# Convolution phase of a two-layer decoder: norm sums two groups behind, mean subtracted by GpSimd, another order of the steps

## What was changed

The sums of the norm stand two groups behind the convolution instead of one, with two buffers for the squares instead of one. The mean is subtracted by GpSimd, and VectorE keeps the multiplication. Three blocks of products (six p1 steps) stand at and between the steps of the first norm, and no convolution does; after it, 16 convolutions follow with the remaining products among the first twelve. The tail's sums ("lsT") stand one block earlier, behind block 8; its norm ("lnT") stands behind block 9 as before.

```diff
-    lns = [("lst", 0)] + [("ln", 0, j) for j in range(16)]
-    for B in range(19):
+    for B in range(10):
         h, c = B // KC, B % KC
-        conv = [("z", 0, 2 * (B - 2)), ("z", 0, 2 * (B - 2) + 1)] if 2 <= B < 10 else [("z", 1, 2 * (B - 11)), ("z", 1, 2 * (B - 11) + 1)] if B >= 11 else []
...
         for i in range(2):
-            if B < 16:
-                steps += [("p1", c, 2 * h + i)]
             if B == 0 and i == 1:
-                steps = steps[:-1] + left + steps[-1:]
-            steps += [("ls",) + x for x in pending]
-            pending = [x[1:] for x in conv[i:i + 1]]
-            if B == 10:
-                steps += lns[:1 + 4] if i == 0 else lns[5:9]
-            elif B == 11:
-                steps += lns[9:13] if i == 0 else lns[13:17]
-            steps += conv[i:i + 1]
+                steps += left
+            steps.append(("p1", c, 2 * h + i))
+            if len(pending) == 2:
+                steps.append(("ls",) + pending.pop(0))
+            if B >= 2:
+                pending.append((0, 2 * (B - 2) + i))
+                steps.append(("z",) + pending[-1])
         if h == 0:
             steps += [("p1T", c), ("sconv", c)]
         order += spread(steps, extra)
-        if B == 9:
-            order += [("lsT",), ("lnT",)]
+        order += [("lsT",)] * (B == 8) + [("lnT",)] * (B == 9)
+    order += [("p1", 2, 2)] + [("ls",) + x for x in pending] + [("lst", 0), ("ln", 0, 0)]
+    order += spread([("p1", 2, 3)] + [("p1", c, 2 + i) for c in (3, 4) for i in range(2)], [("ln", 0, j) for j in range(1, 16)])
+    steps, pending = [], []
+    for j in range(16):
+        if j % 2 == 0 and j < 12:
+            steps.append(("p1", 5 + j // 4, 2 + j // 2 % 2))
+        if len(pending) == 2:
+            steps.append(("ls",) + pending.pop(0))
+        pending.append((1, j))
+        steps.append(("z", 1, j))
+    order += spread(steps, bias[16:])
+    order.append(("ls",) + pending.pop(0))
...
-                for x, t, ready in ((0, zb[i % 2], zb_done), (256, zq, zq_done)):
+                for x, t, ready in ((0, zb[i % 2], zb_done), (256, zq[i % 2], zq_done)):
...
                 act.activation(zb[i % 2][:], z, AF.Copy).then_inc(*zb_done.tick((h, j)))
-                if i >= 1:
-                    act.wait_ge(*ln_full.at(zb_in_order[i - 1]))
-                act.activation(zq[:], z, AF.Square).then_inc(*zq_done.tick((h, j)))
+                act.activation(zq[i % 2][:], z, AF.Square).then_inc(*zq_done.tick((h, j)))
...
                 z = zf[:, 2 * j:2 * j + 2, :]
-                dve.tensor_tensor(z, z, mean[:].unsqueeze(1).broadcast_to([128, 2, 256]), ALU.subtract).then_inc(*ln_dve.tick((h, "sub", j)))
-                dve.wait_ge(*ln_dve.at((h, "sub", j)))
+                dve.wait_ge(*ln_sub.at((h, j)))
                 if j == 0:
                     dve.wait_ge(*ln_act.at((h, "rstd")))
                 dve.tensor_tensor(z, z, rln[:].unsqueeze(1).broadcast_to([128, 2, 256]), ALU.mult).then_inc(*ln_dve.tick((h, j)))
...
+            def subtract_mean(h, j):
+                z = zf[:, 2 * j:2 * j + 2, :]
+                if j == 0:
+                    pool.wait_ge(*ln_dve.at((h, "mean")))
+                    pool.wait_ge(*zq_done.at((h, 15)))
+                pool.tensor_tensor(z, z, mean[:].unsqueeze(1).broadcast_to([128, 2, 256]), ALU.subtract).then_inc(*ln_sub.tick((h, j)))
+
...
+                elif step[0] == "ln":
+                    subtract_mean(step[1], step[2])
```

More of the change, by code:

```diff
@@ L236, in conv_order @@
     bias = [("bias", p, f) for p in range(4) for f in range(KC)]
-    lns = [("lst", 0)] + [("ln", 0, j) for j in range(16)]
-    for B in range(19):
+    for B in range(10):
         h, c = B // KC, B % KC
-        conv = [("z", 0, 2 * (B - 2)), ("z", 0, 2 * (B - 2) + 1)] if 2 <= B < 10 else [("z", 1, 2 * (B - 11)), ("z", 1, 2 * (B - 11) + 1)] if B >= 11 else []
         extra = side[B * n_side:(B + 1) * n_side] if B < 6 else []
-        if 2 <= B < 10:
+        if B >= 2:
             extra = extra + bias[2 * B - 4:2 * B - 2]
-        elif 13 <= B < 17:
-            extra = extra + bias[16 + 4 * (B - 13):20 + 4 * (B - 13)]
         steps = []
         for i in range(2):
-            if B < 16:
-                steps += [("p1", c, 2 * h + i)]
             if B == 0 and i == 1:
-                steps = steps[:-1] + left + steps[-1:]
-            steps += [("ls",) + x for x in pending]
-            pending = [x[1:] for x in conv[i:i + 1]]
-            if B == 10:
-                steps += lns[:1 + 4] if i == 0 else lns[5:9]
-            elif B == 11:
-                steps += lns[9:13] if i == 0 else lns[13:17]
-            steps += conv[i:i + 1]
+                steps += left
+            steps.append(("p1", c, 2 * h + i))
+            if len(pending) == 2:
+                steps.append(("ls",) + pending.pop(0))
+            if B >= 2:
+                pending.append((0, 2 * (B - 2) + i))
+                steps.append(("z",) + pending[-1])
         if h == 0:
@@ L466, in emit @@
     convst = hi.alloc("convst", [128, KC, 32], F32)
+    m_end = hi.mark()
     afin = pers.alloc("afin", [128, KC], F32)
@@ L500, in emit @@
     rlnT = hi.alloc("rlnT", [128, NS], F32)
+    zq = [hi.alloc("zq1", [128, 2, 256], BF16)]
+    assert hi.off <= m_wd + 2 * NJ * 256
+    hi.off = m_end
     carry = hi.alloc("carry", [128, KC, 4, 8], BF16)
     gflag = hi.alloc("gflag", [128, 32], F32)
-    assert hi.off <= m_wd + 2 * NJ * 256
     hi.off = m_sqr
     zb = [hi.alloc(f"zb{i}", [128, 2, 256], BF16) for i in range(2)]
-    zq = hi.alloc("zq", [128, 2, 256], BF16)
+    zq.insert(0, hi.alloc("zq0", [128, 2, 256], BF16))
     ssm = gsb
@@ L631, in emit @@
                                                                steps("chunk_mul"), steps("chunk_aff"))
-        ln_read = steps("ln_read")
+        ln_read, ln_sub = steps("ln_read"), steps("ln_sub")
         sq_sum = steps("sq_sum")
```

## The computation

```python
def layer_norm(x, g, b):
    xf = x.astype(jnp.float32)
    mu = jnp.mean(xf, axis=-1, keepdims=True)
    var = jnp.mean(jnp.square(xf - mu), axis=-1, keepdims=True)
    return ((xf - mu) * lax.rsqrt(var + EPS)).astype(x.dtype) * g + b

def conformer_conv(h, w_pw1, b_pw1, w_dw, b_dw, ln_g, ln_b, w_pw2, b_pw2, buf):
    a, gate = jnp.split(h @ w_pw1 + b_pw1, 2, axis=-1)
    u = a * jax.nn.sigmoid(gate)
    ...
    z = lax.conv_general_dilated(ext, w_dw[:, None, :].astype(u.dtype), window_strides=(1,), padding='VALID',
                                 dimension_numbers=('NWC', 'WIO', 'NWC'), feature_group_count=d) + b_dw
    z = jax.nn.silu(layer_norm(z, ln_g, ln_b))
    return z @ w_pw2 + b_pw2, ext[:, -(CONV_WIDTH - 1):]
```

## Baseline

| | |
|---|---|
| time, median of 3 runs (lowest to highest) | 2535.29 us (2533.02 to 2540.76) |
| the profiled execution's own time | 2526.62 us |
| its span on the slowest core, core 6 | 2525.1 us |
| spans of the cores | 2505.0 to 2525.1 us |
| TensorE busy | 2217.9 us, 88% |
| ScalarE / VectorE / GpSimd busy | 982.7 / 907.7 / 709.1 us |
| 1655 to 1795 us: TensorE busy, granted clock | 116.46 of 140 us, 0.89 |
| 1795 to 1830 us | 11.61 of 35 us, 0.64 |
| 1830 to 1940 us | 82.46 of 110 us, 0.87 |
| 1940 to 1990 us | 34.28 of 50 us, 0.82 |

### One profiled run, no edit

The page is one execution under the profiler, slowest core; times in us unless marked ns, Lnnn a source line. Parts: engine busy times, 40 slices in busy tenths (PEclk is TensorE's granted clock), DMA queues, the critical chain, the costliest instruction groups (busy, mean ns, idle before and its releaser), DMA issues.

```text
span 2525.1 us, 50559 instructions; the slowest of 8 cores (2505.0 to 2525.1 us)
## 1 busy us (share of the span) xinstructions
PE 2217.9 (88%) x18299; PEld 1280.3 (51%) x18299; DVE 907.7 (36%) x1411; ACT 982.7 (39%) x2078; POOL 709.1 (28%) x862
## 2 busy tenths in 40 slices
PE   1569989999999999589999999978578699999996
PEld 1247666667777667434444444445244244444443
DVE  2813333333443443453221221255534532212222
ACT  1845444444545545344211332253634443212211
POOL 0003443434344443500112111446355001121102
PEclk9779999999999999799999999989789799999998
DMA  9665878774544544642673563455335135725733
GB/s 170 180 101 103 139 120 137 118 134 79 96 86 83 99 77 94 140 100 38 80 102 58 67 86 54 70 79 80 55 55 81 31 51 67 108 51 92 117 67 103
DMA packets 283761, 230.41 MB, mean 91 GB/s; under 512 B 57600, under 2 KB 258816, under 8 KB 283520
## 3 DMA queue, kind: packets, MB, share of 16 engines
q0 software_dynamic: 190816, 151.36, 43.0%
q1 hardware_dynamic: 92704, 75.81, 10.3%
HBM read 336.88 MB, written 33.02 MB: 146 GB/s over the span
## 4 chain that ended last, share of the span: by engine, by line
PE 69%; DMA 10%; ACT 6%; SPq 5%; DVE 5%; issue 4%; POOL 1%; ACTq 0%; DVEq 0%; POOLq 0%
PE ps_b L939 24%; PE ps_b L962 12%; PE ps_b L756 9%; PE ps_b L725 8%; PE ps_b L711 5%; SPq L2109 3%; DMA vout<-vst 2%; DMA Kx<-ckT 2%; SPq L2101 2%; PE ps_b L1006 2%; ACT hT L1114 2%; PE ps_b L804 1%; PE ps_b L778 1%; DMA xstage<-xT 1%; DMA Vx<-cv 1%
## 5 line engine op out<-in xcount | busy, mean ns | idle before, releaser
L939 PE MATMUL ps_b<-hF,wg 128*128 128x512 bf16 x1408 | 332.5, 379 | 1.9 <-ACT hF L1307 1.8
L939 PE MATMUL ps_b<-hF,wu 128*128 128x512 bf16 x1408 | 332.6, 379 | 0.0
L962 PE MATMUL ps_b<-aT,wd 128*128 128x512 bf16 x1408 | 307.1, 379 | 0.2 <-DMA wd<-w_down 0.2
L756 PE MATMUL ps_b<-wq,hT 128*128 128x128 bf16 x4416 | 289.0, 225 | 6.1 <-ACT Vb L1165 3.3
L1649 DVE TENSOR_TENSOR aT<-gsb,ps_b 128x512 bf16<-128x512 f32 x176 | 120.9, 687 | 453.3 <-PE ps_b L939 425.4
L725 PE MATMUL ps_b<-hT,wq 128*128 128x512 bf16 (+2 forms) x1216 | 277.7, 374 | 3.3 <-ACT hT L1114 3.3
L1507 DVE TENSOR_TENSOR Pb<-Pf,Eb 128x512 bf16<-128x512 f32 x192 | 135.8, 707 | 402.1 <-ACT Pf L1177 315.8
L756 PEld LDWEIGHTS ps_b<-wq,hT 128*128 128x128 bf16 x4416 | 273.3, 126 | 6.8 <-issue 6.5
L1325 ACT ACTIVATE gsb<-ps_b 128x512 f32<-128x512 f32 x176 | 105.0, 597 | 373.4 <-PE ps_b L939 373.3
L1928 POOL DMA_DIRECT2D wg<-w_gate x44 | 39.0, 886 | 675.7 <-PE ps_b L939 436.1
L939 PEld LDWEIGHTS ps_b<-hF,wu 128*128 128x128 bf16 x1408 | 137.8, 98 | 166.1
(11 more groups left out here) (214 smaller groups left out, 2986.7 us busy)
## 6 DMA issues: line engine op xcount, KB each, us to landing
wst<-w_mod POOLq DMA_DIRECT2D x24, 1024.0 KB, 16.9
wg<-w_gate POOLq DMA_DIRECT2D x44, 512.0 KB, 5.8
wu<-w_up POOLq DMA_DIRECT2D x44, 512.0 KB, 8.0
wd<-w_down POOLq DMA_DIRECT2D x32, 704.0 KB, 7.3
wq<-wqkv POOLq DMA_DIRECT2D x24, 768.0 KB, 8.5
xstage<-xT SPq DMA_DIRECT2D x16, 1024.0 KB, 8.7
Kx<-ckT POOLq DMA_DIRECT2D x96, 128.0 KB, 3.6
Vx<-cv POOLq DMA_DIRECT2D x96, 128.0 KB, 4.3
```

Source lines behind the costliest of these rows:

```text
L756: ins = pe.matmul(ps[:, qi * 128:(qi + 1) * 128], hT[:, k, tlo:tlo + 127 * r + 1:r], wq[b][:, k, 256:384], start=(k == 0), stop=(k == KC - 1))
L939: ins = pe.matmul(ps[:], wt[:, k, j % 2 * 128:j % 2 * 128 + 128], hcols(hF, p)[:, k, :], start=(k == 0), stop=(k == KC - 1))
L962: ins = pe.matmul(ps[:], wd[q % 2][:, j, :], aT[:, j, p % 2 * 512:p % 2 * 512 + 512], start=(j == 0), stop=(j == NJ - 1))
```

## Measured

The kernel needs nearly the same time, 0.31% less.

The changed kernel takes 2523.3 us (median of all 16 executions), and the ratio to the kernel before is 0.9969 with a 95% interval of 0.9956 to 0.9982: about 8 us faster, where 30 were forecast. In some executions of every kernel one die ran at a lower granted clock; they are left out of all ratios and averages. The 2535.29 us given for the kernel before is the median of its first three executions, and the ratio rests on more of them. The profiled execution took 2523.37 us, its span on the slowest core, core 0, is 2521.7 us.

What follows compares the result with a forecast made beforehand. No single engine was taken to bound the convolution phase; SyncE's queue of copies set the pace from the first norm. Terms 12 + 13 + 4.5 + 3 + 1 - 3, about 30 us, gave 2505 us, range 2489 to 2524.

Steps and rivals of the forecast that it cites:

- the copies on SyncE's queue set the pace: Convolution phase from the first norm onward: the queue's transposing copies set the pace, ten blocks almost without a gap until 1905 us.
- the product blocks put ahead: First norm: product blocks ahead let SyncE's queue start at about 1795 instead of 1807 us, 12 us.
- GpSimd's subtractions: First norm: 16 subtractions on GpSimd at an estimated 1.2 us each, in the stretch where 3 us are taken off.
- closer groups at the end: Behind the queue's end: last groups follow at GpSimd's pace, some 13 us; last convolution ends near 1910 instead of 1935 us.
- the sample tail's earlier sums: Sample tail: sums placed earlier take away a TensorE wait of 4.5 us.
- The first half: First half of the convolution phase: should give perhaps 3 us.
- The second norm: Second norm: gains about 1 us, its 64 copies needing 42 us of the queue whoever subtracts.
- Table loads: First norm: Sigmoid and SiLU alternate five times at 1.28 us a switch; 3 us taken off.
- The way to a slower end: First norm: TensorE's bank waits through gate, SiLUs and GpSimd; norm 30 us longer, queue starves, about 2545 us; slower: chance 0.04.

## Afterwards

### Why the prediction was wrong

The forecast was 2505 us, 30 us faster; measured were 2523.3 us and a ratio of 0.9969, some 8 us. The cause of what was gained: the sums two groups behind. In the kernel before with that alone, the convolution phase took 385.7 us instead of 404.4 and the ratio was 0.9937 (0.9913 to 0.9961). The rest of the change, the order around the first norm and GpSimd's subtraction, brought nothing on top: with all of it the phase took 391.1 us, partly because the queue of copies started later and not earlier. Point by point:

- That the copies on SyncE's queue set the pace from the first norm on, with ten blocks back to back, was right. From the queue's start to the last copies forward it took 104.2 to 105.9 us (medians) in all seven kernels.
- That the product blocks put ahead let the queue start 12 us earlier is the step that failed. Behind the first norm's mean the queue started after 16.1 us, against 13.9 before. Which of the ten blocks goes first made no difference to the full queue; its start counts. The order put one norm step ahead of the product that completes block 10, so the first copies wait for the mean, the deviation, one multiplication, one SiLU, a table load, the sigmoid and the gate. The forecast read them as ready at once, 2 us behind the mean.
- GpSimd's subtractions were put at 1.2 us each. Their length in the first norm was right (1.26 us median on the profiled core), their effect on VectorE was left out. The one multiplication on the path took 6.58 us instead of 0.69 beside a run of six subtractions. With VectorE subtracting in the same order it took 0.69 us, and the queue started 10.2 us behind the mean: the hold is the 5.9 us between 16.1 and 10.2. That leaves 3.7 us over the 13.9 of before, and not 12, and even these are no merit of the product blocks. The kernel before had a hold of its own there: on every core one VectorE operation of the first four groups took 4.34 to 4.54 us instead of 0.69 beside one of GpSimd's diagonal operations of 4.1 to 4.5 us, which the new order, with no convolution in the norm, does not have there. With VectorE subtracting and four norm steps ahead of all further products the queue started at 10.2 us as well. By the Trainium skill, "SBUF — State Buffer", section "Who interferes with whom", a VectorE instruction with two SBUF inputs contends with a GpSimd instruction that reads SBUF, the ports that they share are an exclusive lock, and the order of issue decides who is blocked. The hold of before agrees (the diagonal operation started first and VectorE's ended 0.54 us behind it on the profiled core), and the changed kernel's agrees in direction; but there it lasted for about five subtractions and not for one.
- That closer groups at the end give 13 us was right in mechanism and near in size. From the last copies forward to the last convolution it took 11.9 us instead of 23.0, and 12.1 us with the sums two behind alone. Waits are the smaller part of it: from the last copies forward to the second mean TensorE waited 6.8 us before and 3.9 after (mean over the cores), while its busy time fell from 19.1 to 11.9 us (median). Fewer groups were left (on the profiled core four convolutions started behind the start of the last copy before, two after), and the granted clock there was 0.77 before, 0.89 after and 0.98 with the sums alone (medians); how much is the clock's was not isolated. The forecast also took the queue's end as 1905 us, from a row cut off there; the queue was busy until 1912.9.
- That the sample tail's earlier sums take away 4.5 us was wrong. The sums moved and their wait moved with them, 4.5 us on all cores before and 4.5 to 4.7 us after: VectorE's copy and ScalarE's squares, which they read, are issued in the same step of the list and moved too.
- The first half was to give 3 us. The stretch to the first mean fell by 5.4 us, from 140.4 to 135.0. Over the five kernels with this same first half its medians were 133.9 to 139.4 us, 136.8 on average, so 3.6 us is a fairer figure, and it has to cover the 4.5 us of the tail too. That it is so little has a reason in the waits. TensorE waited 19.3 us in this stretch for ScalarE's copies (mean over the cores); with the sums two behind these waits are gone, but 14.3 us before VectorE's gate stand in their place, and all waits together fell only from 28.4 to 25.0 us. Its busy time fell from 115.1 to 110.1 us, as the granted clock was 0.89 before and 0.93 after (medians); what raised the clock is not shown.
- The second norm was to gain 1 us and gained 1.7, from 55.7 to 54.0; with VectorE subtracting it was 55.2.
- Table loads were to cost 3 us. The turns between SiLU and sigmoid cost nothing once the queue was full. With four norm steps first and the products still single, the ten blocks took 105.7 us, with pairs 105.3.
- The way to a slower end that the forecast named was that TensorE's next product waits for the gate, the SiLUs and GpSimd, and the queue starves. The first half of it came: between the first mean and the last copies forward TensorE's waits for the gate grew from 12.7 to 41.3 us (mean over the cores). The queue did not starve, 105.9 us against 104.9.

In sum, by medians over the cores: -5.4, +2.2 (queue start), +1.0 (ten blocks), -11.1 and -1.7 make -15.0 of 404.4, and the whole phase fell by 13.3 us; small parts between these make the difference. Some 8 us of it came through in the time. The time is that of the slowest of 8 cores: over 9 executions of the kernel before and 13 of the changed one, taken on different occasions, the slowest core's span fell from 2527.7 us to 2519.5 on average, and the median core's from 2519.0 to 2507.7, 11.3 us. So the middle core kept most of the gain, and the spread between the cores grew. Why it grew stays open. Open also is why the first stretch was shorter with the sums two behind alone (131.4 us) than in the five kernels of the new order; the ranges over the cores, 127.8 to 137.2 and 130.8 to 142.6, overlap, and the granted clock was no higher there (0.93).

### What to carry to other kernels

Where a queue of small copies is full for 105 us as here, neither the order of its blocks nor the number of turns of the engines beside it is worth anything; the moment of its first block and the work behind its last one are, so follow the chain to that first block through every engine, in the order that the steps really have. A sum or a reduction on TensorE that reads what other engines make of its own last result belongs at least as many steps behind as that round trip takes; but a wait that is removed counts only as far as no other one, here that for the gate, takes its place. Before work is moved to GpSimd to relieve VectorE, look at which VectorE instruction will stand beside it, and which one stands beside GpSimd's work already: one that the path needs can lose several times its own length.

### What the runs showed of the hardware

- A VectorE multiplication of two SBUF operands, 0.69 us alone, took 6.57 or 6.58 us on all 8 cores when it started 0.1 us into a run of six GpSimd subtractions of 1.26 us. In the second norm, beside sixteen subtractions back to back (25.55 us), the single multiplications took 0.67 to 1.75 us, and there the subtractions grew instead, to a median of 1.73 us. What decides between the two was not isolated.
- In the kernel before, the same multiplication took 4.34 or 4.35 us on three cores, and a subtraction of the same shape 4.54 us on the other five, where one GpSimd operation of 4.1 to 4.5 us (a set of diagonals, 128x2304 bf16) stood beside it.
- Changing between SiLU and sigmoid cost 1.28 us a time, and the next activation started 0.02 us behind the load (load at 1807.30, activation at 1808.60 us). The Trainium skill, "ScalarE: Activation LUTs", section "What ACT_TABLE_LOAD costs", adds a drain of 1.38 us to each switch; no idle time of that size stands beside the loads in this trace.
